# Seven block products in place of eight for 12 of the 44 steps of the last down projection

**Profile.** How to read it: one execution, slowest core, us unless ns; L and a number is a source line. 1 busy time by engine, 2 the same in 40 slices (tenths; PEclk the granted TensorE clock), 3 DMA queues, 4 the chain that set the end, 5 groups by cost and what they waited for, 6 DMA issues and landing times.

```text
span 2216.0 us, 34772 instructions
## 1 busy us (share of the span) xinstructions
PE 2209.4 (100%) x12470; PEld 1935.2 (87%) x12470; DVE 1484.4 (67%) x1753; ACT 1177.3 (53%) x1409; POOL 14.3 (1%) x21
## 2 busy tenths in 40 slices
PE   9999999999999999999999999999999999999999
PEld 8888898888888888888899888888888888888887
DVE  7666556677777777555578888667777777774443
ACT  7565555555555555444455466555555555553333
POOL 0000000000000000000010000000000000000000
PEclk9999999999999999999999999999999999999999
DMA  7555555555555555565566544555555656566664
GB/s 270 166 168 177 171 162 181 195 185 190 189 193 186 189 190 191 190 190 189 191 212 198 177 157 139 161 183 191 182 198 181 194 184 198 180 193 201 201 199 136
DMA packets 113829, 411.55 MB, mean 186 GB/s; under 512 B 12769, under 2 KB 13537, under 8 KB 113761
## 3 DMA queue, kind: packets, MB, share of 16 engines
q1 hardware_dynamic: 112320, 406.70, 56.5%
q10 hardware_dynamic: 1008, 2.30, 0.3%
q0 software_dynamic: 432, 1.57, 0.2%
HBM read 408.42 MB, written 2.10 MB: 185 GB/s over the span
## 4 chain that ended last, share of the span: by engine, by line
PE 99%; DMA 0%; SPq 0%; DVE 0%; ACT 0%; issue 0%; DVEq 0%
PE psum L1301 99%; DMA raw<-w_all 0%; PE psum L1621 0%; PE psum L1557 0%; DVE w_lo L747 0%; ACT w_hi L289 0%; SPq L237 0%; SPq L235 0%; DVE upad L822 0%; SPq L236 0%; SPq L234 0%; DVEq L83 0%
## 5 line engine op out<-in xcount | busy, mean ns | idle before, releaser
L747 DVE TENSOR_TENSOR w_lo<-raw,w_hi 128x1024 fp32r<-128x1024 f32 x769 | 935.6, 1224 | 678.6 <-ACT w_hi L289 672.8
L1301 PE MATMUL psum<-xg,w_hi 128*128 128x512 f32 (+1 forms) x3936 | 1358.3, 392 | 1.9 <-DVE w_lo L747 1.0
L289 ACT CAST w_hi<-raw 128x1024 fp32r<-128x1024 f32 x770 | 803.1, 1049 | 771.4 <-PE psum L1301 767.6
L1301 PE MATMUL psum<-xg,w_lo 128*128 128x256 f32 (+1 forms) x3920 | 1090.8, 278 | 0.0
L1301 PEld LDWEIGHTS psum<-xg,w_hi 128*128 128x128 f32 x3936 | 736.0, 187 | 156.7 <-issue 2.2
L1301 PEld LDWEIGHTS psum<-xg,w_lo 128*128 128x128 f32 x3920 | 742.6, 189 | 2.6 <-issue 2.2
L1301 PE MATMUL psum<-hid,w_hi 128*128 128x512 f32 x704 | 244.1, 391 | 0.0
L1301 PE MATMUL psum<-w_hi,hid 128*128 128x512 f32 x704 | 217.9, 390 | 0.0
L1301 PE MATMUL psum<-hid,w_lo 128*128 128x256 f32 x704 | 197.4, 280 | 0.0
L1301 PE MATMUL psum<-att,w_hi 128*128 128x512 f32 x512 | 178.8, 393 | 0.0
L1301 PEld LDWEIGHTS psum<-hid,w_hi 128*128 128x128 f32 x704 | 131.7, 187 | 28.6
(11 more groups left out here) (176 smaller groups left out, 1062.9 us busy)
## 6 DMA issues: line engine op xcount, KB each, us to landing
raw<-w_all SPq DMA_DIRECT2D x770, 512.0 KB, 3.8
xres<-x_in SPq DMA_DIRECT2D x3, 512.0 KB, 9.0
cst<-consts_in ACTq DMA_DIRECT2D x2, 768.0 KB, 6.6
raw<-w_all SPq DMA_DIRECT2D x2, 256.0 KB, 3.6
xres<-x_in SPq DMA_DIRECT2D x2, 256.0 KB, 3.8
out_t<-part POOLq DMA_DIRECT2D x1, 512.0 KB, 7.3
out_t<-conv POOLq DMA_DIRECT2D x1, 512.0 KB, 7.4
out_t<-gates POOLq DMA_DIRECT2D x1, 512.0 KB, 7.0
```

The source lines that it names most:

```text
L289: act.copy(w_hi[:, c % RING, :], raw[:, c % RING, :]).then_inc(hi_ready, 1)
L747: dve.tensor_tensor(w_lo[:, c % RING, :], raw[:, c % RING, :], f32(w_hi[:, c % RING, :]), ALU.subtract).then_inc(lo_ready, 1)
L1301: return pe.matmul(o, lhsT, rhs, start=start, stop=True, skip_group_check=True)
```

**Old kernel.**

- median of 3 runs: 2217.53 us
- span of the profiled execution, first to last instruction: 2216.0 us
- PE busy in it: 2209.4 us (100%)
- DVE busy: 1484.4 us (67%)
- ACT busy: 1177.3 us (53%)
- granted TensorE clock, mean: 1.000
- first matmul of the last down projection: 1970.33 us
- last matmul ends: 2212.67 us

**Task.**

```python
def _conv_ffn(h, w_up, conv_w, conv_b, w_down):
    u = h @ w_up
    ...
    gate, val = jnp.split(c, 2, axis=-1)
    return (jax.nn.silu(gate) * val) @ w_down
...
        h = _rmsnorm(x, ffn_norm_g[i])
        x = x + _conv_ffn(h, ffn_w_up[i], ffn_conv_w[i], ffn_conv_b[i], ffn_w_down[i])
```

**Patch.** The two groups of 512 columns that were done one after the other are now done together: two passes (`g` = 0, 1) over 1024 columns, with four accumulating banks (0 to 3: token half 0 or 1 by column half 1 or 2). Each pass has 22 steps, one for each pair of contraction tiles, and a step has two pieces of weights. The host lays the pieces out anew (`_down_pairs`): piece a has the first tile's columns (second half first), piece b the second tile's. In an ordinary step (`C`, function `eight`) PE does eight block products, 24 matmuls, as before. In a `S` step (`seven`) it does seven, by a Strassen-like scheme: four use sums of weight blocks, four use combinations of activations, and four of the products go to banks 4 to 7, whose content is combined into the results once per pass (`drain`, `final`). Pass 0 has `S` at positions 7, 10, 13, 16 and 19, pass 1 at 0, 3, 6, 9, 12, 15 and 18.

For a `S` step DVE makes the weight sums (`weight_sums`: 1024, 512 and 512 columns), ACT rounds four places of the ring in place of two (512, 1024, 1024 and 1024 columns), and DVE makes their four low parts. The sums stand in `conv` and `gates`. `lo_ready`, for which SP waits with the loads, is raised by two at the last of the four. PE's waits in a `S` step are on `seven_lo` for its first three places.

The activation combinations are made once for each of the seven pairs that use them, during pass 0: DVE `y_combine` (512, 256, 128, 128 columns, each dependent on the one before), ACT `y_high`, DVE `y_low`. They stand at positions 5, 6, 8, 11, 14, 15 and 17 of pass 0, in DVE's and in ACT's list ahead of that step's own roundings and low parts.

PE seeds banks 0 to 3 at the start of the pass; for pass 1 it does this inside the first step, which is a `S`, after DVE has finished banks 2, 0, 1, 3 of pass 0 (`final`). The last step of a pass (`eight_by_bank`) goes bank by bank so that they finish one after another. Outputs are stored in eight transfers of 512 columns, the last of them in two halves.

```diff
@@ -70,6 +70,37 @@
...
+
+L1_DN = NPIECES - DN
+DUO = FF // 256
+KINDS = ("CCCCCCCSCCSCCSCCSCCSCC",
+         "SCCSCCSCCSCCSCCSCCSCCC")
+Y_PAIRS = (7, 10, 13, 16, 19, 1, 3)
+
+
+class Step:
+    def __init__(self, g, pos, pair, piece, slot, seven, of):
+        self.g, self.pos, self.pair, self.piece, self.slot = g, pos, pair, piece, slot
+        self.seven, self.of = seven, of
+
+
+def down_steps():
+
+    steps, piece, slot, of = [], L1_DN, L1_DN, 0
+    for g in range(2):
+        sevens = iter(Y_PAIRS if g else sorted(Y_PAIRS[:KINDS[0].count("S")]))
+        rest = iter([p for p in range(DUO) if g == 0 or p not in Y_PAIRS])
+        for pos, kind in enumerate(KINDS[g]):
+            pair = pos if g == 0 else next(sevens) if kind == "S" else next(rest)
+            steps.append(Step(g, pos, pair, piece, slot, kind == "S", of))
+            piece, slot, of = piece + 2, slot + (4 if kind == "S" else 2), of + (kind == "S")
+    return steps
+
+
+STEPS = down_steps()
+DRAIN_AT = [KINDS[g].rindex("S") + 1 for g in range(2)]
+Y_AT = {5: 0, 6: 1, 8: 2, 11: 3, 14: 4, 15: 5, 17: 6}
 
 C_TRI, C_ONE, C_AVG, C_ID, C_SBM, C_CM, C_COS, C_SIN = 0, 128, 256, 384, 512, 640, 1024, 1280
 NC = 1536
...
@@ -575,20 +623,54 @@
...
+            def y_high(y):
+
+                act.wait_ge(y_terms, y + 1)
+                if y == 0:
+                    act.wait_ge(piece_used, L1_DN)
+                act.copy(xg[:, 2 * y:2 * y + 2, 0:T], y_buf[y % 2][:, M2].rearrange("p (k t) -> p k t", k=2)).then_inc(y_hi, 1)
...
+            def out_tokens():
+
+                for st in STEPS[5:]:
+                    if st.g == 0 and st.pos in Y_AT:
+                        y_high(Y_AT[st.pos])
+                    if st.seven:
+                        high(st.piece, st.slot, M2)
+                        high_sums(st.of, t13_ready, conv_f, st.slot + 1)
+                        high_sums(st.of, t24_ready, gates_f, st.slot + 2)
+                        high(st.piece + 1, st.slot + 3)
+                    else:
+                        if st.piece >= L1_DN + 11:
+                            high(st.piece, st.slot)
+                        high(st.piece + 1, st.slot + 1)
+                    if st.pos == DRAIN_AT[st.g]:
+                        drain(st.g)
+                act.wait_ge(fin, 9)
+                act.dma_start(out_tok[:, 1, D - T:D], upad_f[:, HALF + T:PIECE]).then_inc(tail_stored, 16)
 
             mlp_layer(0)
 
...
+            def low(src, slot, half, done, n=1):
+
+                dve.wait_ge(hi_ready, slot + 1)
+                dve.tensor_tensor(w_lo[:, slot % RING, half], src, f32(w_hi[:, slot % RING, half]), ALU.subtract).then_inc(done, n)
+
+            def weight_sums(st):
+
+                a, b = st.piece % RING, (st.piece + 1) % RING
+                for c in (st.piece, st.piece + 1):
+                    dve.wait_ge(raw_full[c % RING], 16 * (c // RING + 1))
+                if b == a + 1:
+                    dve.tensor_tensor(conv[:, :, :].rearrange("p (n h) t -> p n (h t)", n=2), raw[:, a:a + 2, M2],
+                                      raw[:, a, M1].unsqueeze(1).to_broadcast([P, 2, HALF]), ALU.add).then_inc(t13_ready, 1)
+                else:
+                    dve.tensor_tensor(conv_f[:, M1], raw[:, a, M2], raw[:, a, M1], ALU.add)
+                    dve.tensor_tensor(conv_f[:, M2], raw[:, b, M2], raw[:, a, M1], ALU.add).then_inc(t13_ready, 1)
+                dve.wait_ge(t13_ready, st.of + 1)
+                dve.tensor_tensor(gates_f[:, M1], conv_f[:, M1], raw[:, b, M2], ALU.add).then_inc(t2_ready, 1)
+                dve.wait_ge(t2_ready, st.of + 1)
+                dve.tensor_tensor(gates_f[:, M2], gates_f[:, M1], raw[:, b, M1], ALU.add).then_inc(t24_ready, 1)
+
...
+            def y_combine(y):
+
+                k = 2 * Y_PAIRS[y]
+                x4 = y_buf[y % 2][:, M1].rearrange("p (n t) -> p n t", n=4)
+                y4 = y_buf[y % 2][:, M2].rearrange("p (n t) -> p n t", n=4)
+                dve.tensor_tensor(y_buf[y % 2][:, M1].rearrange("p (k t) -> p k t", k=2), f32(hid[:, k:k + 2, 0:T]), f32(hid[:, k:k + 2, T:2 * T]),
+                                  ALU.add).then_inc(y_sum, 1)
+                dve.wait_ge(y_sum, y + 1)
+                dve.tensor_tensor(y4[:, 0:2, :], x4[:, 1:2, :].to_broadcast([P, 2, P]), x4[:, 0:4:3, :], ALU.subtract).then_inc(y_75, 1)
+                dve.wait_ge(y_75, y + 1)
+                dve.tensor_tensor(y4[:, 2, :], x4[:, 0, :], y4[:, 1, :], ALU.subtract).then_inc(y_6, 1)
+                dve.wait_ge(y_6, y + 1)
+                dve.tensor_tensor(y4[:, 3, :], x4[:, 2, :], y4[:, 2, :], ALU.subtract).then_inc(y_terms, 1)
+
+            def y_low(y):
+
+                dve.wait_ge(y_hi, y + 1)
+                dst = xg[:, 2 * y:2 * y + 2, :]
+                dve.tensor_tensor(dst[:, :, T:2 * T], y_buf[y % 2][:, M2].rearrange("p (k t) -> p k t", k=2), f32(dst[:, :, 0:T]),
+                                  ALU.subtract).then_inc(y_ready, 1)
+
+            def drain(g):
+
+                dve.wait_ge(p1_copied, g + 1)
+                dve.tensor_tensor(part_f[:, M2], psum[:, 7, :], part_f[:, M1], ALU.subtract).then_inc(v_made, 1)
+                dve.wait_ge(v_made, g + 1)
+                dve.tensor_tensor(upad_f[:, M1], psum[:, 6, :], part_f[:, M2], ALU.add).then_inc(v3_made, 1)
+                dve.tensor_tensor(part_f[:, M2], psum[:, 5, :], part_f[:, M2], ALU.add).then_inc(t_made, 1)
+                dve.wait_ge(v3_made, g + 1)
+                dve.tensor_tensor(upad_f[:, M2], psum[:, 5, :], upad_f[:, M1], ALU.add).then_inc(drained, 1)
+
+            def final(g, j, slots_used):
+
+                bank, o, _, _ = FINALS[j]
+                if j < 3:
+                    dve.wait_ge(bank_done, 3 * g + j + 1)
+                else:
+                    dve.wait_ge(piece_used, slots_used)
+                if j == 0:
+                    dve.wait_ge(t_made, g + 1)
+                    dve.wait_ge(drained, g + 1)
+                if g and j == 3:
                     for n in range(2):
-                        dve.tensor_copy(upad[:, 2 * th + n, 0:T], psum[:, 6 + th, n * T:(n + 1) * T]).then_inc(tail_ready, 1)
+                        c = slice(n * T, (n + 1) * T)
+                        dve.tensor_tensor(o[:, c], psum[:, bank, c], o[:, c], ALU.add).then_inc(fin, 1)
+                else:
+                    dve.tensor_tensor(o, psum[:, bank, :], o, ALU.add if j else ALU.subtract).then_inc(fin, 1)
+
...
+            def out_tokens():
+
+                dve.wait_ge(h_ready, 2 * UPG)
+                end = [st.slot + 2 for st in STEPS if st.pos == DUO - 1]
+                for st in STEPS[5:]:
+                    y = Y_AT.get(st.pos) if st.g == 0 else None
+                    a, b = st.piece % RING, (st.piece + 1) % RING
+                    if y is not None:
+                        y_combine(y)
+                    if st.seven:
+                        weight_sums(st)
+                        low(raw[:, a, M2], st.slot, M2, seven_lo)
+                        low(conv_f, st.slot + 1, slice(0, PIECE), seven_lo)
+                        if st.g and st.pos == 0:
+                            for j in range(4):
+                                final(0, j, end[0])
+                        low(gates_f, st.slot + 2, slice(0, PIECE), seven_lo)
+                        low(raw[:, b, :], st.slot + 3, slice(0, PIECE), lo_ready, 2)
+                    else:
+                        if st.piece >= L1_DN + 11:
+                            low(raw[:, a, :], st.slot, slice(0, PIECE), lo_ready)
+                        low(raw[:, b, :], st.slot + 1, slice(0, PIECE), lo_ready)
+                    if y is not None:
+                        y_low(y)
+                    if st.pos == DRAIN_AT[st.g]:
+                        drain(st.g)
+                for j in range(4):
+                    final(1, j, end[1])
 
             dve.wait_ge(hi_half, 1)
             dve.tensor_tensor(w_lo[:, 0, 0:HALF], raw[:, 0, 0:HALF], f32(w_hi[:, 0, 0:HALF]), ALU.subtract).then_inc(lo_half, 1)
...
+            def seven(st):
+
+                k, y, first = 2 * st.pair, Y_PAIRS.index(st.pair), st.pos == KINDS[st.g].index("S")
+                opening = st.g == 1 and st.pos == 0
+                pe.wait_ge(seven_lo, 3 * st.of + 1)
+                if first and st.g:
+                    pe.wait_ge(drained, 1)
+                if first and st.g == 0:
+                    pe.wait_ge(acc_free, GROUPS + 4 + 2 * UPG)
+                three(psum[:, 4, :], hid, k, 0, st.slot, M2, first).then_inc(piece_used, 1)
+                pe.wait_ge(seven_lo, 3 * st.of + 2)
+                pe.wait_ge(y_ready, y + 1)
+                three(psum[:, 5, :], xg, 2 * y, 1, st.slot + 1, M1, first)
+                three(psum[:, 6, :], xg, 2 * y, 0, st.slot + 1, M2, first).then_inc(piece_used, 1)
+                pe.wait_ge(seven_lo, 3 * st.of + 3)
+                last = three(psum[:, 7, :], xg, 2 * y + 1, 0, st.slot + 2, M1, first)
```

(90 more changed lines are left out.)

90 lines of the change are left out of this document (34 added, 56 removed).

**Forecast.** PE's matmuls were taken to bound the kernel. Terms of -8.2 + 10.6 + 1.1 + 1.0 + 0.2 = +4.7 us gave a forecast of 2222.2 us, with 2218.8 to 2228.5 us for 8 in 10.

**After the run.** Run time stayed within half a per cent, up by 0.43%.

The changed kernel takes 2227.62 us (median of 5 runs, 2226.71 to 2228.06) beside 2217.53 us for the kernel before on the same chip. The ratio is 1.0043 with a 95% interval of 1.0031 to 1.0056: slower by 0.4%, 10.1 us. The forecast was slower, +4.7 us.

A forecast was written before the change was run, and what follows sets the result against it.

The forecast's parts named there:

- The gain: Twelve `S` steps do seven products in place of eight, 36 matmuls fewer on PE: -8.2 us.
- The chain behind an `S` step: Pass 0, after positions 7, 10, 13, 16: ACT and DVE alternate for 7.22 us against PE's 4.76; waits sum to 10.6 us.
- 2.57 with the restart: PE's wait of 2.46 us behind an `S` step of pass 0, with its slower first matmul included.
- extra 0.3 behind position 16: DVE, late from the combination at 15, reaches the fourth place about 0.3 later, making that wait 2.9 us.
- Position 15: Pass 0, after another combination's step: helpers need 6.4 us against PE's 5.4, so 1.1 us lost with the restart.
- The turn of the pass: PE's wait for `gates`' low part in pass 1's first step, 1.0 us (0 to 1.9); pass 0's last step, 0.2.
- sign of being wrong: Matmuls behind a wait spaced 0.45 would show that the granted clock had fallen, against the forecast.
- third rival: The granted clock falls to 1.2 GHz behind each of pass 0's four waits, 10.9 us more: 2233; chance 0.07.
- second rival: Raw pieces requested in pairs land late, so six later `S` steps of pass 1 wait: +3 to +4.2, 2226; chance 0.16.
- 3.8 us for a landing: Time from issue to landing of one raw piece, used to judge whether pass 1's `S` steps would wait.
- first rival: ACT's and DVE's work stays hidden and PE gains its 8.2 us: 2209.4 us; chance of over 0.2% gain 0.06.
- wide range: The range for 8 in 10, 2218.8 to 2228.5 us, for the whole kernel's time.

The follow-up runs named there:

- pass 1 run: The changed kernel with `S` steps in pass 1 alone, pass 0 having 22 ordinary steps: 2213.92 us, ratio 0.9983 to the kernel before.
- order run: The changed kernel with the activation combinations of pass 0 moved behind the step's own roundings and low parts: 2216.36 us, ratio 0.9994 to the kernel before.
- run with both edits: The changed kernel with combinations moved behind the step's own work and `lo_ready` raised once each at second and fourth places: 2212.45 us, ratio 0.9975.
- early request alone: The changed kernel with `lo_ready` raised once each at an `S` step's second and fourth places, combinations not moved: 2225.95 us, ratio 1.0037.
- busy run: The changed kernel with ten added matmuls on zeros ahead of positions 8, 11, 14 and 17 of pass 0: 2224.3 us, ratio 1.003.

**Why the prediction was right and wrong.**

**The gain.** Right: 36 matmuls fewer, 8.2 us. The pass 1 run bears out the price of one product.

**The chain behind an `S` step.** Right in place, number and cause: four waits, behind positions 7, 10, 13 and 16, the first at 2013.9. The 2.57 with the restart stood for 2.66. Two hand-overs were off and cancelled, which was luck: DVE to ACT took 0.03 (L928 ends at 2013.69, ACT starts at 2013.72) where I had 0.13, and DVE to PE took 0.14 (2016.55 to 2016.69) where I had 0.04. Two more were short: from PE to ACT's rounding 0.25 where I had 0.19, and from there to DVE 0.10 (2010.65 to 2010.75) where I had 0.04. The extra 0.3 behind position 16 didn't show, in part for the reason of the next point; with PE kept busy it was 0.1. The order run shows the cause.

**Position 15.** Forecast 1.1, measured none. The chain is there: with PE kept busy the wait is 0.83. In the changed kernel PE ran the step before at 1.2 GHz for a while and came 1.6 us later itself. One loss hid the other, so keeping PE busy won 3.3 us and not all of 4.8.

**The turn of the pass.** 1.0 and 0.2 forecast, 0.7 and 0.9 measured; the sum of 1.2 stood for 1.6. That it came so near was luck, for the chain was not the one that I had summed. I let DVE's last `final` (0.60) and the low part follow T, the start of the `S` step, and came to 2.06 with DVE idle, no wait. But ACT's rounding of the `gates` place waits for PE too, and that costs 1.05. The run with both edits shows this path by itself (T is 2089.78 there):

```profile
2090.03 1.05 ACT L638 CAST w_hi<-gates 128x1024 fp32r<-128x1024 f32 x1 [3.49 <-PE psum L1469]
...
2090.36 0.68 DVE L962 TENSOR_TENSOR upad<-psum,upad 128x512 f32<-128x512 f32 x1
2091.12 1.23 DVE L898 TENSOR_TENSOR w_lo<-gates,w_hi 128x1024 fp32r<-128x1024 f32 x1
...
2092.40 0.50 PE L1469 MATMUL psum<-w_hi,xg 128*128 128x512 f32 x1 [0.42 <-DVE w_lo L898]
```

DVE is through with its last `final` (L962) at 2091.04 and waits for ACT. From T the path takes 2.62 (2092.40 - 2089.78) against 2.04 on PE: 0.58. In the changed kernel T is 2104.01 and PE starts at 2106.62, 2.61 later, with DVE's last `final` ending at about the same time as ACT's rounding. The wait is 0.4 us in these two, in the pass 1 run and in the one with the early request alone. It is 1.8 to 1.9 in the busy and the order run; in the latter DVE's weight sums began only when the piece of 6.7 us had landed.

**The clock: the step that failed.** The sum held PE's clock at 1.00 and put nothing for it. It fell behind three of four waits, 4.8 us, and matmuls started 0.43 apart there, nearly the 0.45 that I had named as a sign of being wrong. I had the mechanism as the third rival, with the right place, but gave it 0.07, on the ground that the waits of 1.0 us before had left the clock alone and that the bursts between were long. The runs with waits of chosen length show that this was no ground: behind eight waits of 1.3 to 1.4 us there was no fall, behind eight of 1.9 to 2.0 one, behind eight of 2.5 to 2.6 four. Its price was 1.6 us a fall, not 2.7, as it ended before the piece did. The rule that I cited from the Trainium skill ("TensorE: Matmul & The Clock Gate", section "HAM oscillation — how this bites in real kernels"), that recurring waits bring the lower clock back, the trace bears out in part: 3 falls behind 4 waits in the changed kernel and 4 behind 8 in the kernel before with added waits, so not behind each, and with bursts that were not short.

**Late raw pieces, the second rival.** Partly the case, though the 3.8 us for a landing was the median of the whole kernel, where this stretch had 4.3 before the change. In pass 1 of the changed kernel the small waits add up to 1.0 us, far from 3 to 4.2. With the large waits gone it counted for more: 3.9 us between the runs with and without the earlier request.

**The cover holds, the first rival.** Not as the kernel is written. It held but for two waits, 2.0 us (1.40 and 0.58 from start to start), after two edits, one to the order and one to a semaphore.

The forecast of +4.7 us with its own range to 2224.5 was too low, and the measured time lies in the wide range only because that reached to the rivals. Of the 5.4 us missing, 4.8 are the clock, 1.0 the small waits in pass 1, 0.4 the turn and 0.3 not assigned; the absent wait at position 15 gave 1.1 back.

What stays open: why some waits of the same length have a fall behind them and others none. The number of falls differs between executions of one kernel. Of the 11 of the kernel with the moved combinations, seven have a mean granted clock of 1.000 (2214.8 to 2217.2 us), three 0.999 and the profiled one 0.998 (2220.2 us). All 11 with the earlier request too have 1.000 and lie between 2211.9 and 2213.9 us. Only one execution of each kernel was profiled, so where the clock fell in the others isn't shown.

**What to carry to other kernels.**

Work that is hidden by the busy shares (DVE at 70%) can still be on the path by its place in the list. Behind a step that uses up the helpers' lead, trace the chain from the moment at which the next place comes free, and put side work that has time behind the step's urgent instructions, not ahead. Charge a wait of PE of 2.4 us or more with what the clock may take after it, about 1.6 us in 9 of 16 cases here; shorter ones of 1.8 to 2.0 us had it in 4 of 11. And raise a semaphore that requests transfers at the last reader of each buffer, not once for two.

**What the runs showed of the hardware.**

- In the kernel before with added waits, idle times of PE of 1.4 us left the granted clock at 1.00 in 8 of 8 cases, of 2.0 us in 7 of 8, of 2.5 us in 4 of 8 (each in one profiled execution); in the other kernels it fell behind waits of 2.4 us in 5 of 8 (three in the changed kernel, two with the earlier request alone) and behind 1.8 to 1.9 us in 3 of 3 (two in the order run, one in the busy run). Each fall cost about 1.6 us, in an ordinary step about eight matmuls started 0.43 us apart. The first slow matmul came 0.3 to 1.6 us after PE had resumed, not at once.
- Ten matmuls on a moving operand of zeros, added to a live bank, in each of the four long waits held the clock at 1.00 there, where it had fallen at three of the four.
- Transfers of 512 KB asked for close together with others took 5.3 and 6.7 us to land in the chain of the order run; the median of the stretch from 1990 to 2200 us was 4.5, that of the whole kernel 3.4.
